# Low halves of the head weights made by GpSimd instead of VectorE, in a two-layer fp32 transformer step on one core

## The chip, the cores and the metric

The kernel runs on one core of a Trainium2 chip. Times are device microseconds (us) of one launch; the kernel before takes 2051.72 us as the median of three runs (2050.86 to 2054.24). Five engines work side by side and meet at semaphores: TensorE (PE) multiplies and transposes, VectorE (DVE) and ScalarE (ACT) work elementwise, GpSimd (POOL) too, and SyncE (SP) issues the DMAs. PEld is TensorE's loading of weights.

## The reference

Two layers on a sequence of 512 tokens of width 2048, batch 1, all in fp32. Each layer is

```
mod = silu(c) @ ada_w[layer] + ada_b[layer]          # shift, scale, gate
h   = rms_norm(x, norm_w[layer]) * (1 + scale) + shift
y   = even_mixer(h) if layer == 0 else odd_mixer(h)
x   = x + gate * y
```

and a last `rms_norm` follows. The even mixer projects `h @ w_in`, then runs, for each of eight heads, a differential attention (two softmaxes, `a = p0 - lam * p1`, block-wise causal over four blocks of 128 queries) and a gated delta rule (causal convolution of four taps, SiLU, normalized q and k, chunks of 64 tokens with a triangular solve and a recurrent state), gates both with `silu(z)` and multiplies with `w_out`. The odd mixer is a sliding-window attention of 32 heads.

## The kernel before

Every large product is made in three passes: a value v is split into hi (v copied into an fp32r tile) and lo = v - hi, and TensorE adds hi*hi, lo*hi and hi*lo in PSUM (L537, L538, L539). The activations stay split in SBUF (`mov_hi`, `mov_lo`, 16 chunks of 128x512). The weights come as 133 column tiles of 128 columns (1 MB each): SyncE loads tile n into `w_raw[n % 2]`, ScalarE writes `w_hi` in four quarters of 128x512 (`split_hi`, L999), VectorE writes `w_lo` in four quarters (`split_lo`, L1341), one tile ahead of TensorE. A quarter of `w_lo` waits for its quarter of `w_hi`; TensorE waits on `w_lo_ok`, which counts all quarters in the order of the tiles, and SyncE reuses a `w_raw` buffer when the four low halves made from it are counted.

Order: a first stage (adaptive norm of layer 0, tiles 0 and 1), the eight heads (tiles 1 to 64, eight a head; TensorE works on tile N_L0 + c while tile N_L0 + c + 1 is split), a tail (the rest of head 7, and the first tiles of `w_out`), then the output of layer 0, the four sliding-window groups and the last output.

A head is written as 64 slots, eight to a tile. In each slot TensorE does 6 matmuls of its column tile (`proj_slot`), and stages of the head stand at given slots in each engine's program: tables `head_stages` and `tail_stages` on each engine. The attention of head h runs in the first slots of head h + 1 (`tail_stages(before)`), beside that head's convolution. Each engine takes its instructions strictly in the order written. On VectorE, an even slot ends with one step of a sum for the later adaptive-norm weights (`ada_slot`, L1367, `ada_acc += silu_c * ada_t`, two SBUF operands of 128x512), an odd slot with one `split_lo`.

The names and lines that the text uses, for block b of the attention: TensorE `scores(b)` (L745) writes two score matrices to PSUM; VectorE `biased(b)` (L1587, then L1592 for the extremes) reads them; ScalarE `exps(b)` (L1120); VectorE `combine(b)` (L1598 to L1601) normalizes and subtracts; TensorE `turn(b)` (L754) transposes. `turn` stands at slots 5, 8, 13 and 18, `combine` one slot earlier. The convolution: ScalarE `to_raw` (L1065) copies a finished projection from PSUM, VectorE `conv` (L1458, three of L1460), ScalarE's tanh (L1071) and VectorE's SiLU (L1471), ScalarE's square (L1075). `conv(h, 1)`'s first two taps stand at slot 16, ahead of `combine(3)`. The triangular inverse begins at slot 32 with L1530 and L1531 on VectorE and L641 on TensorE; its later steps alternate L641 and VectorE's L1542.

GpSimd's program is short: at the very end it scales five of the sixteen output chunks (L1835) while VectorE scales the other eleven (L1825).

Of the kernel before, what the change touches and what calls it, by code (L numbers as in the profile page):

```python
# [7 lines left out]
F32 = mybir.dt.float32  # L8
F32R = mybir.dt.float32r
ALU = mybir.AluOpType  # L10
# [3 lines left out]
P = 128  # L14
# [14 lines left out]
SLOTS = 8  # L29
# [49 lines left out]
def build(nc, t, debug=None):  # L79
    ctx = ExitStack()  # L80
    with ctx:
        def sb(name, shape, dt=F32, where=ctx):
            return where.enter_context(nc.sbuf_tensor(name, shape, dt))

        def sem(name):
            return ctx.enter_context(nc.semaphore(name))
# [5 lines left out]
        w_raw = [sb(f"w_raw{i}", [P, KC * P]) for i in range(2)]  # L92
        w_hi = [sb(f"w_hi{i}", [P, KC * P], F32R) for i in range(2)]
        w_lo = [sb(f"w_lo{i}", [P, KC * P], F32R) for i in range(2)]
# [140 lines left out]
        w_hi_ok = sem("w_hi_ok")  # L235
        w_lo_ok = sem("w_lo_ok")
# [117 lines left out]
        N_BA, N_L0, N_OUT0, N_KV, N_L1, N_OUT1 = 0, 1, 65, 81, 85, 117  # L354
        N_END = 133

        def w_ring(n0):
            return n0 % 2
# [973 lines left out]
        def _(dve):  # L1332
# [3 lines left out]
            def split_lo(n0, m, it, q):  # L1336

                r = w_ring(n0)
                dve.wait_ge(w_hi_ok, it * (4 * m) + (4 * n0 + q + 1))
                c = slice(q * 4 * P, q * 4 * P + 4 * P)  # L1340
                V.tensor_tensor(w_lo[r][:, c], w_raw[r][:, c], w_hi[r][:, c].bitcast(F32), ALU.subtract)\  # L1341
                    .then_inc(w_lo_ok, 1)
# [131 lines left out]
            def z_silu(h, c):  # L1474
                dve.wait_ge(tanh_ok, h * 5 + (3 if c == 3 else 5))
                off = (NH0 if c == 3 else 0) * T
                V.scalar_tensor_tensor(out=res[:, bass.ds(h * T + off, T)], in0=cq[:], scalar=1.0, in1=PJ[w_ring(N_L0 + c)],
                                       op0=ALU.add, op1=ALU.mult).then_inc(silu_ok, 1)
# [125 lines left out]
            def tail_stages(h):  # L1604
                st = {}
                for c in range(1, TT):
                    st.setdefault(SCAN[c][0] - 64, []).append(lambda c=c: new_values(h, c))
                    if c < TT - 1:
                        st.setdefault(SCAN[c][1] - 64, []).append(lambda c=c: new_state(h, c))
                for b in range(TT):  # L1610
                    st.setdefault(DA_S[b], []).append(lambda b=b: biased(h, b))
                    st.setdefault(DA_T[b] - 1, []).append(lambda b=b: combine(h, b))
                st.setdefault(24, []).append(lambda: gated(h, GO, tA, WDN, NH0, grn_ok, gy_ok))
                st.setdefault(29, []).append(lambda: gated(h, OA, pa[1], WSUB, 0, drn_ok, dy_ok))
                return st

            def head_stages(h):
                st = {10: [lambda: conv(h, 0, (0, 1))], 12: [lambda: conv(h, 0, (2, 3))], 14: [lambda: conv_silu(h, 0)],
                      16: [lambda: conv(h, 1, (0, 1))], 17: [lambda: conv(h, 1, (2, 3))], 19: [lambda: conv_silu(h, 1)],
                      20: [lambda: spread_g(h)],  # L1620
                      23: [lambda: norm_mul(h)], 25: [lambda: decay_exponents(h)],
                      27: [lambda: kk_decay(h)], 34: [lambda: qk_decay(h)], 35: [lambda: k_scaled(h, 0)],
                      39: [lambda: k_scaled(h, 1)], 43: [lambda: corner_beta(h)], 31: [lambda: q_decay(h)], 33: [lambda: z_silu(h, 3)],
                      37: [lambda: conv(h, 2, (0, 1))], 41: [lambda: conv(h, 2, (2, 3))], 45: [lambda: conv_silu(h, 2)],
                      I0: [lambda: inverse_start(h)],
                      I0 + 24: [lambda: across(h)], 58: [lambda: u_scaled(h)],
                      SCAN[0][0]: [lambda: new_values(h, 0)], SCAN[0][1]: [lambda: new_state(h, 0)]}
                for l in range(1, 6):
                    st.setdefault(I0 + 4 + 4 * (l - 1), []).append(lambda l=l: inverse_level(h, l))
                return st  # L1630

            def ada_slot(h, s):
                a = s // 2
                kk = a % KC
                dve.wait_ge(in_ada[kk // 2 % 2], h * 128 + (64 * (a // KC) + 16 * (kk // 4 + 1)))
                if kk > 0:
                    dve.wait_ge(ada_used, h * 32 + a)
                else:
                    wait(dve, ada_sum, h * 2 + a // KC)
                ada_tile(kk)  # L1640

            def ada_finish(h, i):
                dve.wait_ge(ada_sum, h * 2 + (1 + i))
                c = bass.ds(h * 8 + (32 + 4 * i), 4)
                V.tensor_tensor(mod[:, c], OA[:, 0:4], ada_b[:, c], ALU.add).then_inc(ada_out, 1)

            def head(h, before=None):
                st = head_stages(h)
                if before is not None:
                    for s, fs in tail_stages(before).items():  # L1650
                        st[s] = fs + st.get(s, [])
                else:
                    for slot, stage in ((9, gates_a), (12, gates_b), (19, gates_c), (21, gates_d)):
                        st[slot] = [stage] + st.get(slot, [])
                for s in range(NC0 * SLOTS):
                    for g in st.get(s, []):
                        g()
                    if s == 32:
                        ada_finish(h, 0)
                    if s % 2 == 0:  # L1660
                        ada_slot(h, s)
                    else:
                        split_lo(N_L0 + s // SLOTS + 1, 8, h, s % SLOTS // 2)
                ada_finish(h, 1)
                z_silu(h, 7)

            head(0)
            for h in range(1, NH0):
                head(h, h - 1)
            tail = tail_stages(NH0 - 1)  # L1670

            def split_y(j):

                k = LATE[j]
                dve.wait_ge(hi_ok, KC + j + 1)
                V.tensor_tensor(mov_lo[:, k * T:k * T + T], res[:, k * T:k * T + T],  # L1676
                                mov_hi[:, k * T:k * T + T].bitcast(F32), ALU.subtract).then_inc(lo_ok, 1)

            for s in range(max(tail) + 1):
                for g in tail.get(s, []):  # L1680
                    g()
                if s < SLOTS - 1:
                    split_y(2 * s)
                    split_y(2 * s + 1)
                if s < SLOTS and s % 2 == 1:
                    split_lo(N_OUT0 + 1, 0, 0, s // 2)
            split_y(KC - 2)
# [140 lines left out]

        @block.gpsimd
        def _(pool):  # L1830
            pool.wait_ge(frs_ok[1], 1)
            pool.wait_ge(fsc_ok, N_POOL)
            for n in range(N_POOL):
                y = res[:, n * T:n * T + T]
                nc.gpsimd.tensor_tensor(y, y, rs2[1][:], ALU.mult).then_inc(po_ok, 1)  # L1835
# [54 lines left out]
```

## Time and profile before

| | |
|---|---|
| median of 3 runs | 2051.72 us |
| the profiled execution: time, span of its instructions | 2052.22 us, 2050.4 us |
| PE busy | 1938.8 us (95%) |
| DVE busy | 1125.7 us (55%) |
| ACT busy | 743.7 us (36%) |
| POOL busy | 6.4 us (0%) |
| mean granted TensorE clock | 0.981 of full speed |
| L1341, the low halves of weights, DVE | 532 instructions, 354.4 us |

A row of the timeline gives an instruction's start and length, the operation, the tile written and those read, and in brackets how long the engine had idled before it and what ended that. A row of a group of instructions gives their number, busy time, mean of one in ns, and the idle time before them. Instructions of one engine overlap a little, so that the next start is often earlier than the end before. Idle time of an engine on which nobody waits costs nothing.

### The profile page before, as it was taken

What the parts mean: (1) busy time and instruction counts of PE and PEld (TensorE: products, weight loads), DVE (VectorE), ACT (ScalarE), POOL (GpSimd) and SP (SyncE); (2) the same over time, 40 slices, a digit from 0 to 9 for tenths busy, and PEclk for the clock granted to TensorE, in tenths of its full rate; (3) what the DMA queues carried; (4) which work ended last, traced back from release to release, by engine and by line L of the source; (5) the groups of instructions that cost most, each with busy time, mean ns of one, the idle gap of its engine ahead of it and who ended that gap; (6) DMA issues with size and microseconds to landing.
All of it is one profiled execution on the core that took longest, in us unless ns stands there. A gap on an engine that the chain in (4) does not pass through costs nothing.

```text
span 2050.4 us, 27204 instructions
## 1 busy us (share of the span) xinstructions
PE 1938.8 (95%) x10990; PEld 1497.7 (73%) x10990; DVE 1125.7 (55%) x2060; ACT 743.7 (36%) x1552; POOL 6.4 (0%) x9
## 2 busy tenths in 40 slices
PE   7889999999999999999999699989999999998996
PEld 1358877778787777877777488877777777776885
DVE  0366675766757667576665533364555445554333
ACT  2453342432425234242333422263444334444221
POOL 0000000000000000000000000000000000000001
PEclk9999999999999999999999899999999999999998
DMA  9854443444443433434442144431222222213233
GB/s 392 351 206 146 141 132 125 134 140 130 132 133 124 155 124 125 154 123 134 127 142 93 57 152 141 139 134 62 82 69 73 77 83 72 78 62 108 106 125 113
DMA packets 58299, 266.20 MB, mean 130 GB/s; under 512 B 6464, under 2 KB 6848, under 8 KB 40640
## 3 DMA queue, kind: packets, MB, share of 16 engines
q1 hardware_dynamic: 58176, 264.48, 38.2%
q8 instruction: 87, 1.43, 0.3%
q14 instruction: 36, 0.29, 0.0%
HBM read 255.54 MB, written 8.91 MB: 129 GB/s over the span
## 4 chain that ended last, share of the span: by engine, by line
PE 84%; DVE 7%; ACT 4%; DMA 3%; issue 1%; SPq 0%; DVEq 0%; ACTq 0%
PE psum L537 23%; PE psum L539 21%; PE psum L538 21%; PE psum L641 3%; PE psum L902 2%; DMA ada_p<-in_ada_first 1%; PE psum L555 1%; PE psum L930 1%; DMA ada_t<-in_ada_first 1%; PE psum L914 1%; DVE ada_acc L1367 1%; PE psum L763 1%; DVE pa L1587 1%; PE psum L745 1%; DMA w_raw<-in_w_pack 1%
## 5 line engine op out<-in xcount | busy, mean ns | idle before, releaser
L537 PE MATMUL psum<-mov_hi,w_hi 128*128 128x512 f32 x2128 | 875.5, 411 | 34.7 <-DVE mov_lo L1676 11.4
L539 PE MATMUL psum<-mov_hi,w_lo 128*128 128x512 f32 x2128 | 837.1, 393 | 0.0
L538 PE MATMUL psum<-mov_lo,w_hi 128*128 128x512 f32 x2128 | 836.1, 393 | 0.0
L537 PEld LDWEIGHTS psum<-mov_hi,w_hi 128*128 128x128 f32 x2128 | 403.0, 189 | 156.7 <-issue 63.2
L1341 DVE TENSOR_TENSOR w_lo<-w_raw,w_hi 128x512 fp32r<-128x512 f32 x532 | 354.4, 685 | 211.2 <-ACT w_hi L999 210.7
L539 PEld LDWEIGHTS psum<-mov_hi,w_lo 128*128 128x128 f32 x2128 | 403.0, 189 | 89.1
L538 PEld LDWEIGHTS psum<-mov_lo,w_hi 128*128 128x128 f32 x2128 | 404.2, 190 | 78.3 <-issue 3.8
L999 ACT ACTIVATE w_hi<-w_raw 128x512 fp32r<-128x512 f32 x532 | 309.1, 621 | 5.0 <-DMA w_raw<-in_w_pack 4.8
L1367 DVE SCALAR_TENSOR_TENSOR ada_acc<-ada_t,silu_c,ada_acc 128x512 f32<-128x512 f32 x240 | 177.6, 740 | 1.1 <-DMA ada_t<-in_ada_late 0.4
L1708 DVE SCALAR_TENSOR_TENSOR res<-psum,mod,xr 128x512 f32<-128x512 f32 x32 | 24.0, 750 | 167.0 <-PE psum L539 167.0
L1268 ACT ACTIVATE pr<-pr,st 128x256 f32<-128x256 f32 x128 | 63.4, 497 | 114.5 <-DVE st L1761 114.5
L1225 ACT ACTIVATE osq<-res 128x512 f32<-128x512 f32 x30 | 19.0, 632 | 230.2 <-DVE res L1708 230.2
L1752 DVE SCALAR_TENSOR_TENSOR pr<-dist,const,psum 128x512 f32<-128x512 f32 x64 | 45.0, 744 | 92.7 <-PE psum L902 92.7
L1102 ACT ACTIVATE AT<-psum 128x256 f32<-128x256 f32 x40 | 15.3, 383 | 179.0 <-PE psum L641 179.0
L1542 DVE TENSOR_TENSOR XX<-XX,psum 128x512 f32<-128x512 f32 x32 | 22.0, 686 | 77.0 <-PE psum L641 77.0
L1126 ACT ACTIVATE AT<-psum 128x128 f32<-128x128 f32 (+3 forms) x32 | 14.0, 438 | 121.9 <-PE psum L754 121.9
L641 PEld LDWEIGHTS psum<-XX,AT 64*64 64x64 f32 x1280 | 44.2, 134 | 14.1 <-issue 14.1
L641 PE MATMUL psum<-XX,AT 64*64 64x64 f32 x1280 | 53.4, 221 | 0.0
L1120 ACT ACTIVATE pa<-pa,stat 128x128 f32<-128x128 f32 (+3 forms) x64 | 35.5, 556 | 46.5 <-DVE stat L1592 46.5
L1263 ACT ACTIVATE q<-psum 128x512 f32<-128x512 f32 x16 | 9.6, 597 | 110.8 <-PE psum L539 110.8
L1276 ACT ACTIVATE prT<-psum 128x896 f32<-128x896 f32 x32 | 29.4, 920 | 52.9 <-PE psum L914 52.9
L902 PE MATMUL psum<-kcur,q 64*128 64x256 f32 x256 | 36.3, 402 | 11.2 <-ACT q L1263 9.0
(264 smaller groups left out, 1618.8 us busy)
## 6 DMA issues: line engine op xcount, KB each, us to landing
w_raw<-in_w_pack SPq DMA_DIRECT2D x133, 1024.0 KB, 5.7
ada_t<-in_ada_late SPq DMA_DIRECT2D x128, 512.0 KB, 3.6
x_in<-in_ada_first SPq DMA_DIRECT2D x32, 512.0 KB, 9.1
ada_t<-in_ada_first SPq DMA_DIRECT2D x16, 512.0 KB, 8.8
ada_p<-in_ada_first SPq DMA_DIRECT2D x16, 512.0 KB, 9.1
res<-in_x_t SPq DMA_DIRECT2D x4, 1024.0 KB, 12.0
xr<-in_x_t SPq DMA_DIRECT2D x16, 256.0 KB, 3.5
x_spill<-res SPq DMA_DIRECT2D x16, 256.0 KB, 6.6
```

The costliest lines, as they stand in the source:

```text
L537: mm(PJ[r], w_hi[r][:, ks], mov_hi[:, kt], start=(j == 0), stop=False)
L538: mm(PJ[r], w_hi[r][:, ks], mov_lo[:, kt], start=False, stop=False)
L539: ins = mm(PJ[r], w_lo[r][:, ks], mov_hi[:, kt], start=False, stop=(j == KC - 1))
L641: ins = mm(out_ap[R[r], c], lhs(r, i, c), rhs(r, i, c), start=True, stop=True)
L902: ins = mm((SA0, SA1)[r][:, n % 2 * 256:n % 2 * 256 + 256], q1[R[r], w * T + n * P:w * T + n * P + P], kcur[R[r], n * P:n * P + 256], star ...
L999: f(w_hi[r][:, c], w_raw[r][:, c], ACT.Copy).then_inc(w_hi_ok, 1)
L1120: f(pa[m][:, 0:E], pa[m][:, 0:E], ACT.Exp, scale=-1.0, bias=stat[:, m:m + 1], accum_out=stat[:, 2 + m:3 + m]).then_inc(da_p, 1)
L1268: f(pr[u % 2][:, n * 256:n * 256 + 256], pr[u % 2][:, n * 256:n * 256 + 256], ACT.Exp, scale=-1.0, bias=st1[u % 2][:, n:n + 1], accum_out= ...
L1276: f(prT[u % 2][:, P:1024], psum[:, 4:6, :].rearrange("p a c -> p (a c)")[:, P:1024], ACT.Copy)\
L1341: V.tensor_tensor(w_lo[r][:, c], w_raw[r][:, c], w_hi[r][:, c].bitcast(F32), ALU.subtract)\
L1367: ins = V.scalar_tensor_tensor(out=ada_acc[:], in0=w, scalar=c, in1=ada_acc[:], op0=ALU.mult, op1=ALU.add)
L1752: V.scalar_tensor_tensor(out=pr[r][:, hf * 512:hf * 512 + 512], in0=dist1[:, hf * 512:hf * 512 + 512], scalar=con("slope1")[:, g * GH + 2 ...
```

## The change

GpSimd gets a loop over the weight tiles 2 to 65 (`N_L0 + 1` to `N_OUT0`), which are split during the heads, with four subtractions each, 256 in all. Each waits for its quarter of `w_hi`; the first also waits for the eight low halves that VectorE still makes for tiles 0 and 1. In the heads VectorE's `split_lo` in the odd slots is gone. From tile 66 on VectorE makes them as before, and in slot 1 of the tail it first waits until GpSimd's last low half is counted.

```diff
@@ VectorE, head(h): slots
                     if s % 2 == 0:
                         ada_slot(h, s)
-                    else:
-                        split_lo(N_L0 + s // SLOTS + 1, 8, h, s % SLOTS // 2)
@@ VectorE, tail after the heads
+                if s == 1:
+                    dve.wait_ge(w_lo_ok, 4 * N_OUT0 + 4)
                 if s < SLOTS and s % 2 == 1:
                     split_lo(N_OUT0 + 1, 0, 0, s // 2)
@@ GpSimd
         def _(pool):
+            for n in range(N_L0 + 1, N_OUT0 + 1):
+                if n == N_L0 + 1:
+                    pool.wait_ge(w_lo_ok, 4 * n)
+                for q in range(4):
+                    pool.wait_ge(w_hi_ok, 4 * n + q + 1)
+                    c = slice(q * 4 * P, q * 4 * P + 4 * P)
+                    nc.gpsimd.tensor_tensor(w_lo[w_ring(n)][:, c], w_raw[w_ring(n)][:, c], w_hi[w_ring(n)][:, c].bitcast(F32),
+                                            ALU.subtract).then_inc(w_lo_ok, 1)
             pool.wait_ge(frs_ok[1], 1)
```

VectorE's order in slots 8 to 12 of a head from the second on: `ada_acc` (L1367) is the sum for the later norms, `ck` the convolution, `stat` and L1598 to L1599 the start of `combine(2)`.

```order
 L1592 TENSOR_REDUCE stat<-pa1 128x1
 L1367 SCALAR_TENSOR_TENSOR ada_acc<-ada_t,silu_c,ada_acc 128x512
-L1341 TENSOR_TENSOR w_lo1<-w_raw1,w_hi1 128x512
 L1458 TENSOR_SCALAR ck<-raw,params 128x512
 L1460 SCALAR_TENSOR_TENSOR ck<-raw,params,ck 128x512
 L1367 SCALAR_TENSOR_TENSOR ada_acc<-ada_t,silu_c,ada_acc 128x512
-L1341 TENSOR_TENSOR w_lo1<-w_raw1,w_hi1 128x512
 L1598 RECIPROCAL stat<-stat 128x2
 L1599 TENSOR_TENSOR stat<-stat,small 128x2
```

Two low halves go from between the block's reductions and `combine(2)`; the other instructions keep their order.

VectorE's order in slots 25 to 32 of the same head, up to the start of the inverse (`XX`, L1531); `pa0` and `pa1` are attention buffers, `AT` holds the matrix to be inverted, and an operand `psum` is read from PSUM.

```order
 L1494 TENSOR_TENSOR pa0<-pa0,const 128x512
-L1341 TENSOR_TENSOR w_lo1<-w_raw1,w_hi1 128x512
 L1367 SCALAR_TENSOR_TENSOR ada_acc<-ada_t,silu_c,ada_acc 128x512
 L1508 TENSOR_TENSOR AT<-psum,pa0 64x256 x2
 L1510 TENSOR_TENSOR AT<-AT,beta 128x256
 L1511 TENSOR_TENSOR tmpQ<-psum,pa0 64x256
-L1341 TENSOR_TENSOR w_lo1<-w_raw1,w_hi1 128x512
 L1367 SCALAR_TENSOR_TENSOR ada_acc<-ada_t,silu_c,ada_acc 128x512
 L1576 SCALAR_TENSOR_TENSOR pa1<-psum,small,pa1 128x512
 L1578 TENSOR_TENSOR res<-res,pa1 128x512
-L1341 TENSOR_TENSOR w_lo1<-w_raw1,w_hi1 128x512
 L1367 SCALAR_TENSOR_TENSOR ada_acc<-ada_t,silu_c,ada_acc 128x512
```

Three low halves are seen to go here; a fourth stands a little ahead of these rows, after L1487 (slot 23), and a fifth behind them, ahead of L1530 (slot 31).

GpSimd's whole program now, with what each row waits for (L1837 is the new loop, L1843 the scaling at the end that was L1835):

```order
L1829 UNCONDITIONAL_BRANCH [waits barrier_Pool_Activation_PE_DVE_SP_gather]
L1837 ISA
L1837 TENSOR_TENSOR w_lo<-w_raw,w_hi 128x512 [waits w_hi_ok,w_lo_ok]
L1837 TENSOR_TENSOR w_lo<-w_raw,w_hi 128x512 [waits w_hi_ok] x255
L1843 TENSOR_TENSOR res<-res,rs 128x512 [waits fsc_ok,frs_ok1]
L1843 TENSOR_TENSOR res<-res,rs 128x512 x4
```

The 256 subtractions stand ahead of the five that were its only work.

## Rows read from the trace of the kernel before

**Rows 1.** Busy time by engine in the head stage (us, busy (instructions))

```profile
core 0: us, PE busy (x) PEld busy (x) DVE busy (x) ACT busy (x) POOL busy (x), PEclk, DMA share, GB/s
160.00:1140.00 980.00, 957.40 (x6245) 758.82 (x6245) 654.59 (x1242) 342.22 (x705) 0.00 (x0) 0.99 0.40 130
```

**Rows 2.** TensorE's waits in the same stretch: us in total, times, longest

```profile
PE psum L754 <- DVE pa L1601: 17.3, 14, 2.2
```

**Rows 3.** Busy time in 10 us around `turn(3)`, heads 1 and 3

```profile
266.00:276.00 10.00, 7.87 (x39) 6.33 (x37) 8.08 (x15) 3.01 (x7) 0.00 (x0) 0.83 0.63 211
...
519.00:529.00 10.00, 7.87 (x46) 6.32 (x45) 9.35 (x17) 4.61 (x10) 0.00 (x0) 1.00 0.61 195
```

**Rows 4.** Groups of VectorE's instructions in the head stage

```profile
L1341 DVE TENSOR_TENSOR w_lo<-w_raw,w_hi 128x512 fp32r<-128x512 f32 x249 | 170.5, 685 | 64.3 <-ACT w_hi L999 64.0
L1367 DVE SCALAR_TENSOR_TENSOR ada_acc<-ada_t,silu_c,ada_acc 128x512 f32<-128x512 f32 x229 | 169.4, 740 | 0.6
L1542 DVE TENSOR_TENSOR XX<-XX,psum 128x512 f32<-128x512 f32 x32 | 22.0, 686 | 77.0 <-PE psum L641 77.0
```

**Rows 5.** The end: GpSimd's timeline; the group of VectorE's instructions beside it

```profile
2036.82 6.16 POOL L1835 TENSOR_TENSOR res<-res,rs 128x512 f32<-128x512 f32 x5 [2036.38 <-ACTq L81]
...
L1825 DVE SCALAR_TENSOR_TENSOR res<-res,params,psum 128x512 f32<-128x512 f32 x11 | 7.3, 743 | 3.1 <-ACT psum L1327 3.1
```

**Rows 6.** VectorE's timeline in slots 11 to 17 of head 2

```profile
383.74 0.68 DVE L1341 TENSOR_TENSOR w_lo<-w_raw,w_hi 128x512 fp32r<-128x512 f32 x1
384.34 0.16 DVE L1598 RECIPROCAL stat<-stat 128x2 f32<-128x2 f32 x1
...
385.19 0.62 DVE L1601 SCALAR_TENSOR_TENSOR pa<-pa,stat 128x384 f32<-128x384 f32 x1
...
390.34 0.68 DVE L1341 TENSOR_TENSOR w_lo<-w_raw,w_hi 128x512 fp32r<-128x512 f32 x1
390.94 0.68 DVE L1471 SCALAR_TENSOR_TENSOR ck<-tmpK,ck 128x512 f32<-128x512 f32 x1
...
392.20 0.68 DVE L1341 TENSOR_TENSOR w_lo<-w_raw,w_hi 128x512 fp32r<-128x512 f32 x1
392.94 0.49 DVE L1458 TENSOR_SCALAR cq<-raw,params 128x512 f32<-128x512 f32 x1
...
395.83 0.75 DVE L1601 SCALAR_TENSOR_TENSOR pa<-pa,stat 128x512 f32<-128x512 f32 x1
```

**Rows 7.** ScalarE's timeline in the same slots

```profile
381.38 1.14 ACT L999 ACTIVATE w_hi<-w_raw 128x512 fp32r<-128x512 f32 x2
...
391.29 0.61 ACT L999 ACTIVATE w_hi<-w_raw 128x512 fp32r<-128x512 f32 x1
...
392.34 0.57 ACT L1065 ACTIVATE raw<-psum 128x512 f32<-128x512 f32 x1
392.81 0.61 ACT L999 ACTIVATE w_hi<-w_raw 128x512 fp32r<-128x512 f32 x1
```

**Rows 8.** TensorE's timeline there: `turn(2)` and `turn(3)`

```profile
385.86 0.55 PE L754 MATMUL psum<-const,pa 128*128 128x128 f32 x3 [0.33 <-DVE pa L1601]
...
396.64 1.11 PE L754 MATMUL psum<-const,pa 128*128 128x128 f32 x4 [2.13 <-DVE pa L1601]
```

**Rows 9.** Timelines of ScalarE, VectorE and TensorE up to slot 32

```profile
413.21 0.61 ACT L999 ACTIVATE w_hi<-w_raw 128x512 fp32r<-128x512 f32 x1
...
414.21 0.62 ACT L999 ACTIVATE w_hi<-w_raw 128x512 fp32r<-128x512 f32 x1
...
419.50 1.68 ACT L999 ACTIVATE w_hi<-w_raw 128x512 fp32r<-128x512 f32 x3
...
426.35 0.42 DVE L1531 TENSOR_TENSOR XX<-AT,const 128x256 f32<-128x256 f32 x1
...
427.19 0.68 PE L641 MATMUL psum<-const,XX 64*64 64x64 f32 x16
```

**Rows 10.** VectorE's timeline at the end of head 2

```profile
486.77 0.68 DVE L1341 TENSOR_TENSOR w_lo<-w_raw,w_hi 128x512 fp32r<-128x512 f32 x1
...
490.14 0.69 DVE L1477 SCALAR_TENSOR_TENSOR res<-cq,psum 128x512 f32<-128x512 f32 x1 [1.96 <-ACT cq L1082]
```

## The prediction

> **What bounds the kernel now.** I first read the busy times of the head stage alone: TensorE is busy 957.4 of 980 us [rows 1]. So the heads are TensorE's own work, and a change on other engines can take away at most the 22.6 us in which it idles there, or add to them. Next, who makes it wait: of that idle time 17.3 us, in 14 pieces of up to 2.2 us, stand before the transposes of L754 (`turn`), and VectorE's L1601 (the end of `combine`) ends them [rows 2]. These are two pieces in each of seven heads. In the head at 380 to 400 us they are 0.33 us before the three transposes of block 2 and 2.13 us before the four of block 3 [rows 8]. After the longer piece the granted clock is affected in some heads: a stretch of 10 us around it shows 0.83, that is some 1.7 us at full speed lost to the level of 1.2 GHz, in four of the seven heads, and 1.00 in the other three [rows 3] (one row of each kind). VectorE's own low halves, 249 in this stage at 685 ns, wait 64.0 us for ScalarE's high halves; VectorE waits further 77.0 us for TensorE before 32 instructions of the inverse, 2.4 us each [rows 4]. VectorE is not full, but around slots 8 to 18 and 23 to 32 of a head it runs without a gap (none of its instructions in [rows 6] shows idle time before it), and there TensorE depends on it.
>
> **What the change removes.** 256 low halves leave VectorE. One costs it 0.60 us from its start to the next instruction's (383.74 to 384.34) [rows 6], so 154 us of its queue. What that is worth is decided at three places of a head, and I work them out on the head at 380 us, first as if GpSimd disturbed nobody.
> (a) Block 2, slots 9 to 12: two low halves stand ahead of `combine`, which ends at 385.19 + 0.62 = 385.81. Without them it ends at 384.6. TensorE is there at 385.86 - 0.33 = 385.53, so the whole 0.33 us goes and 0.9 us of room is left.
> (b) Block 3: this chain is not VectorE's alone. `conv` of the next column tile (392.94) waits for ScalarE's copy of the projection (392.34 + 0.57 = 392.91), stands in front of `combine`, and holds it up until 395.83 + 0.75 = 396.58 [rows 6, 7]. Between `conv` and `combine` there is no low half to take out. The two in front of it (390.34, 392.20) only bring forward the SiLU at 390.94, and by that ScalarE's square in front of the copy, at most by the 0.60 us of one of them. So 0.6 us of the 2.13 goes, and 1.5 us stays.
> (c) Slots 23 to 32: five low halves go, 3.0 us, but TensorE did not wait here; VectorE ended at 426.35 + 0.42 = 426.77 and L641 began, without idle time, at 427.19 [rows 9]. Nothing is gained; there is 0.42 us of room.
> That makes -0.9 us a head.
>
> **What it adds.** GpSimd does the same subtraction in 6.16 / 5 = 1.23 us [rows 5], 256 times 1.23 = 315 us in some 980 us; each quarter is read by TensorE one column tile later, and a tile is (519 - 266) / 2 / 8 = 15.8 us [rows 3], so its slowness alone is hidden with more than 13 us to spare. The weight load that reuses the buffer comes later by some 0.6 us a tile; its room is the same tile. The added wait (VectorE, tail slot 1, with a weight tile's low halves and the split of the last heads' outputs queued behind it) asks for GpSimd's last four. In a steady head the last low half ends at 486.77 + 0.68 = 487.45, GpSimd's would end 0.6 us later, and VectorE goes on to the next head only at 490.14 [rows 10]: covered, cost 0; uncovered, one GpSimd instruction.
> The open term is what a GpSimd instruction does to VectorE while both work in SBUF. No row of before shows it: the only overlap is at the end, where VectorE's eleven instructions read one operand from PSUM and take 743 ns, beside five of GpSimd [rows 5], no longer than its other instructions of three operands. Nearly all of VectorE's head instructions at (a) to (c) read two SBUF operands (the sums of `ada_acc`, `conv`, `combine`). The hold-up b of one by one GpSimd instruction lies between 0 and 1.23 us; I exclude a gain below zero because GpSimd's work frees nothing that VectorE reads or writes there.
> With b per collision: (a) ScalarE ends two high halves at 382.5 [rows 7], both ready while VectorE is in `conv` ahead of `combine`, so `combine` ends at 384.6 + 2b. (b) one high half (392.81) is ready inside the chain from `conv` to `combine`: -0.6 + b, and another (391.29) just ahead of it, which may take the 0.6 back. (c) Five high halves (413.21, 414.21 and three from 419.50) [rows 9] are ready inside the stretch: 5b - 3.0 - 0.42 if none lies beside VectorE's instructions that read PSUM (L1576, L1493, L1508, L1511 stand there), 3b - 3.42 if two do. At b = 0.6 us the three places give -0.1, 0 and 0: that is the break-even point, half of a GpSimd instruction.
> I take b = 1.23, the upper end. The nearest row, with one SBUF operand, would put it near zero; but that row lacks the very thing in question, a second SBUF operand, and GpSimd's need of 1.23 us where VectorE needs 0.60 makes a collision dearer than what was removed. [...]
> The sum at b = 1.23: (a) 384.6 + 2.46 - 385.53 = 1.53 instead of 0.33, so +1.2. (b) TensorE's arrival and the chain both shift by that; +1.23 for the one collision inside, the 0.6 taken back by the one ahead: +1.2. (c) between 3 x 1.23 - 3.42 = 0.3 and 5 x 1.23 - 3.42 = 2.7, taken at 1.0. Together 3.4 us a head, 23.8 us in seven heads (the first has no attention of a head before it). Clock: three heads kept it full after waits of 2.1 us; with waits of 3.3 us I let half of them lose 1.7 us, +2.6. In the inverse 2.4 us of room before each step takes one collision [rows 4]: 0. Made against the profiled execution, 2050.4 us of span in 2052.2, that is 2052.2 + 26.4 = 2078.6; the median of the three runs is 0.5 lower: 2078. Its own ends: b = 0.9 gives +0.5, +0.3, 0.3, 1.1 us a head, 2060; all of (c) and 1.5 at (b), where the one ahead reaches into the chain, give 5.4 a head, with three clock losses 2095.
>
> **Rivals.** *No hold-up.* GpSimd and VectorE pass each other; then -0.9 us in seven heads, -6.4, and up to four clock losses of 1.7 us shrink with the shorter wait; with one of them, 2044 (2039 to 2047). For it: the undisturbed 743 ns. Against it: that row has no second SBUF operand. It decides as long as b stays under some 0.5 us. *VectorE keeps its turn.* Collisions exist, but back-to-back VectorE instructions are not interrupted, and GpSimd slips in beside those that read PSUM or where VectorE idles; b is then about half and the places cancel: 2051 (2047 to 2058). For it: GpSimd has 13 us to spare, so nothing forces it in. Against it: VectorE's gap-free stretches are the ones in which the high halves come. *GpSimd starves.* If VectorE holds it up until one quarter takes over 15.8 / 4 = 3.95 us, TensorE waits for the low halves at each tile; at 5 us, 64 x (20 - 15.8) = +269, 2320 us. Against it: VectorE is busy 654.6 of 980 us before, 154 of which go [rows 1].
>
> **How the numbers follow.** Hold-up in full 0.55, 2078; no hold-up 0.27; VectorE keeps its turn 0.15; starving 0.03. A difference of 0.2%, 4 us, is what a measurement of this kernel can tell. Faster takes nearly all of the second and some of the third: 0.28; same takes most of the third and the edge of its neighbours: 0.16; slower the rest, 0.56. The range reaches from the middle of the second case to the top of the first, 2042 to 2094; the likeliest case alone is 2060 to 2095.
>
> **What would show it.** GpSimd has 256 more instructions of about 1.23 us, longer where they wait. If b is real, VectorE's instructions with two SBUF operands (L1367 at 740 ns, L1460) have a longer mean in the heads, while L1587 and L1592 keep theirs. TensorE's idle time before L754 grows from 17.3 to some 34 us, and a new wait stands before L641 at slot 32. Wrong: L1367 at 740 ns and less idle time before L754 means no hold-up; idle time before L537 that GpSimd ends means starving.

## The result and the profile after

The changed kernel takes 2081.89 us (median of four runs, 2076.77 to 2084.71) against 2051.29 us of the kernel before beside it (median of four): a ratio of 1.0148, 95% interval 1.0135 to 1.0162. It is slower by 1.5%; 2078 was forecast. The profiled execution took 2076.77 us, with a span of 2075.0. The granted clock of the four runs was 0.979, 0.975, 0.977 and 0.978, in the order of 2076.77, 2084.71, 2082.39 and 2081.38 us: 0.004 of some 2080 us is 8.3 us, about the 7.9 us between the first two.

TensorE's waits in the heads of the changed kernel (us in total, times, longest), to be laid beside [rows 2]:

```profile
PE psum L754 <- DVE pa L1601: 29.3, 14, 3.3
PE psum L641 <- DVE XX L1531: 5.3, 7, 0.8
```

The wait for `combine` grew from 17.3 to 29.3 us, and a new one stands before the inverse at slot 32. That is 12.0 + 5.3 = 17.3 us of the span's 24.6. VectorE's whole load fell all the same; busy time from 160 to 1130 us, before and after:

```profile
160.00:1130.00 970.00, 948.63 (x6202) 752.20 (x6202) 644.80 (x1218) 337.73 (x694) 0.00 (x0) 0.99 0.41 132
160.00:1130.00 970.00, 933.88 (x6090) 738.67 (x6089) 576.39 (x949) 327.43 (x672) 335.71 (x241) 0.99 0.41 131
```

Low halves of 168.4 us (246 of 685 ns) are gone from there, but VectorE's busy time fell by 68.4 us only: what is left on it became some 100 us longer. So the loss is not one of VectorE's total; it lies in where the longer instructions stand. VectorE's groups in the heads after, which answer to [rows 4], and GpSimd's:

```profile
L1367 DVE SCALAR_TENSOR_TENSOR ada_acc<-ada_t,silu_c,ada_acc 128x512 f32<-128x512 f32 x229 | 203.8, 890 | 3.6 <-DVE ada_acc L1367 0.5
L1542 DVE TENSOR_TENSOR XX<-XX,psum 128x512 f32<-128x512 f32 x32 | 22.0, 687 | 124.8 <-PE psum L641 124.8
L1500 DVE TENSOR_TENSOR qg<-cq,gB 128x512 f32<-128x512 f32 x8 | 13.1, 1640 | 0.0
L1837 POOL TENSOR_TENSOR w_lo<-w_raw,w_hi 128x512 fp32r<-128x512 f32 x245 | 342.0, 1407 | 645.4 <-ACT w_hi L999 645.4
```

L1367 has a mean of 890 ns instead of 740; L1542, which reads PSUM, keeps 687. GpSimd's subtraction has a mean of 1407 ns, where a single row of it further down has 1.28 to 1.30 us: it is held up as well. (The 1.23 us of [rows 5] are from one start to the next.) Where a VectorE instruction is caught is seen in head 2, at `combine(2)` (start us, length):

```profile
387.13 0.75 DVE L1460 SCALAR_TENSOR_TENSOR ck<-raw,params,ck 128x512 f32<-128x512 f32 x1
387.91 1.66 DVE L1367 SCALAR_TENSOR_TENSOR ada_acc<-ada_t,silu_c,ada_acc 128x512 f32<-128x512 f32 x1
389.50 0.15 DVE L1598 RECIPROCAL stat<-stat 128x2 f32<-128x2 f32 x1
389.68 1.05 DVE L1599 TENSOR_TENSOR stat<-stat,small 128x2 f32<-128x2 f32 x1
390.77 0.42 DVE L1600 TENSOR_SCALAR pa<-pa,stat 128x384 f32<-128x384 f32 x1
391.23 0.62 DVE L1601 SCALAR_TENSOR_TENSOR pa<-pa,stat 128x384 f32<-128x384 f32 x1
```

GpSimd beside it, two subtractions in one row:

```profile
387.52 3.20 POOL L1837 TENSOR_TENSOR w_lo<-w_raw,w_hi 128x512 fp32r<-128x512 f32 x2 [1.62 <-ACT w_hi L999]
```

The two take 3.20 us where two alone take 2.46. They alternate with VectorE: L1460, which had begun before, keeps its length; L1367 is 0.92 us longer; the second subtraction goes on until 390.72, and L1599, two elements a partition and 0.16 us before, takes 1.05 and ends at 390.73. `combine(2)` ends at 391.85, and TensorE waits for it and, a block later, for `combine(3)`; this answers to [rows 8], and L641 to [rows 9]:

```profile
391.90 0.55 PE L754 MATMUL psum<-const,pa 128*128 128x128 f32 x3 [0.94 <-DVE pa L1601]
...
403.80 0.66 PE L754 MATMUL psum<-const,pa 128*128 128x128 f32 x4 [3.25 <-DVE pa L1601]
...
435.25 0.68 PE L641 MATMUL psum<-const,XX 64*64 64x64 f32 x16 [0.76 <-DVE XX L1531]
```

Instead of 0.33, 2.13 and 0: 0.94, 3.25 and 0.76 us. The second is followed by the lower clock; 10 us around `turn(3)` of heads 1 and 2, with head 1's slot 32 between them, as in [rows 3]:

```profile
271.00:281.00 10.00, 7.15 (x42) 6.03 (x43) 8.26 (x13) 4.95 (x8) 2.39 (x2) 1.00 0.46 160
303.00:313.00 10.00, 9.28 (x63) 7.45 (x64) 4.76 (x10) 2.53 (x5) 2.81 (x3) 0.83 0.56 197
401.00:411.00 10.00, 7.20 (x35) 6.22 (x36) 8.21 (x13) 3.40 (x7) 1.27 (x1) 0.83 0.51 156
```

Heads 2 to 7 all show 0.83 after block 3 (six rows like the last); in head 1 the fall comes at slot 32. So each of the seven heads loses some 1.7 us; before, four did. Over the whole span the loss is (1 - 0.979) x 2075.0 = 43.6 us instead of (1 - 0.981) x 2050.4 = 39.0, so 4.6 us more; with the 17.3 us of waits that makes 21.9 of the 24.6. The rest is not assigned.

### The profile page after: what moved, and what is told of

It reads as the page before. It is cut to its first block, busy times and chain, and to the rows that moved or that the text cites. A ratio compares the mean times of both kernels' runs of the same rounds, so it can differ in the third digit from the quotient of the medians.

```text
span 2075.0 us, 27198 instructions
## 1 busy us (share of the span) xinstructions
PE 1947.9 (94%) x10990; PEld 1504.6 (73%) x10990; DVE 1072.5 (52%) x1804; ACT 744.1 (36%) x1552; POOL 364.2 (18%) x265
## 4 chain that ended last, share of the span: by engine, by line
PE 77%; DVE 12%; ACT 5%; DMA 3%; issue 2%; SPq 0%; DVEq 0%; ACTq 0%
PE psum L537 21%; PE psum L539 20%; PE psum L538 20%; PE psum L641 3%; DVE ada_acc L1367 3%; PE psum L902 2%; DMA ada_p<-in_ada_first 1%; PE psum L930 1%; DMA ada_t<-in_ada_first 1%; PE psum L555 1%; PE psum L914 1%; PE psum L763 1%; DVE pa L1587 1%; PE psum L745 1%; DVE cq L1460 1%
## 5 line engine op out<-in xcount | busy, mean ns | idle before, releaser
L1837 POOL TENSOR_TENSOR w_lo<-w_raw,w_hi 128x512 fp32r<-128x512 f32 x256 | 357.8, 1409 | 785.6 <-ACT w_hi L999 785.5
L1341 DVE TENSOR_TENSOR w_lo<-w_raw,w_hi 128x512 fp32r<-128x512 f32 x276 | 179.3, 687 | 142.5 <-ACT w_hi L999 142.4
L1367 DVE SCALAR_TENSOR_TENSOR ada_acc<-ada_t,silu_c,ada_acc 128x512 f32<-128x512 f32 x240 | 216.5, 902 | 4.3 <-DVE ada_acc L1367 0.5
L1843 POOL TENSOR_TENSOR res<-res,rs 128x512 f32<-128x512 f32 x5 | 6.2, 1258 | 917.4 <-ACT rs L1328 917.4
L1542 DVE TENSOR_TENSOR XX<-XX,psum 128x512 f32<-128x512 f32 x32 | 22.0, 687 | 124.8 <-PE psum L641 124.8
L1102 ACT ACTIVATE AT<-psum 128x256 f32<-128x256 f32 x40 | 15.4, 384 | 186.2 <-PE psum L641 186.2
L641 PEld LDWEIGHTS psum<-XX,AT 64*64 64x64 f32 x1280 | 44.2, 134 | 14.2 <-issue 14.2
L641 PE MATMUL psum<-XX,AT 64*64 64x64 f32 x1280 | 53.4, 221 | 0.0
```

The lines of the kernel that those rows point to most:

```text
L641: ins = mm(out_ap[R[r], c], lhs(r, i, c), rhs(r, i, c), start=True, stop=True)
L1367: ins = V.scalar_tensor_tensor(out=ada_acc[:], in0=w, scalar=c, in1=ada_acc[:], op0=ALU.mult, op1=ALU.add)
L1837: nc.gpsimd.tensor_tensor(w_lo[w_ring(n)][:, c], w_raw[w_ring(n)][:, c], w_hi[w_ring(n)][:, c].bitcast(F32), ALU.subtract).then_inc(w_lo_o ...
```

## The experiments

The theory: a GpSimd instruction that reads SBUF makes VectorE's next two-operand instruction wait for it, one for one. The rival: the loss comes from handing the low halves to another engine. Each ratio is to the kernel before, run on the same chip.

**One column instead of 512.** GpSimd keeps every wait and count; the low halves of the heads' weights are not made.

```diff
-                    c = slice(q * 4 * P, q * 4 * P + 4 * P)
+                    c = slice(q * 4 * P, q * 4 * P + 1)
```

> The changed kernel with GpSimd subtracting one column of each quarter instead of 512, so that the low halves of the heads' weights are left out but every wait and count stays. Hold-up theory (a GpSimd instruction that reads SBUF makes VectorE's next instruction with two SBUF operands wait for its end): almost nothing is held, VectorE is relieved of its low halves, so the first rival's sum holds: 0.9 us a head less than the kernel before, 2044 us (2039 to 2049); L1367 back at 740 ns, TensorE's wait before L754 at 10 to 12 us, none before L641. Rival (the loss comes from handing the low halves over to another engine: later counts, later weight loads, longer semaphore paths): these all stay, so 2065 us or more.

Measured: 2043.1 us, ratio 0.9959 (0.9944 to 0.9975). Its waits in the heads and its group of L1367:

```profile
PE psum L754 <- DVE pa L1601: 12.9, 7, 1.8
...
L1367 DVE SCALAR_TENSOR_TENSOR ada_acc<-ada_t,silu_c,ada_acc 128x512 f32<-128x512 f32 x227 | 168.4, 742 | 3.6 <-DVE ada_acc L1367 0.5
```

Seven pieces are left, those of block 3; block 2 has none. The hand-over alone makes the kernel faster, so the loss is not in it. This is also close to the time that the change would have had if nobody were held up. TensorE's wait is a little longer than the 10 to 12 us expected: the relief at block 3 is 0.29 us a head, not 0.6. There VectorE now waits for ScalarE's copy of the projection:

```profile
L1458 DVE TENSOR_SCALAR cq<-raw,params 128x512 f32<-128x512 f32 x7 | 3.4, 487 | 8.8 <-ACT raw L1065 8.8
```

**Zeros instead of a subtraction.** As much is written, nothing is read.

```diff
-                    nc.gpsimd.tensor_tensor(w_lo[w_ring(n)][:, c], w_raw[w_ring(n)][:, c], w_hi[w_ring(n)][:, c].bitcast(F32),
-                                            ALU.subtract).then_inc(w_lo_ok, 1)
+                    nc.gpsimd.memset(w_lo[w_ring(n)][:, c].bitcast(F32), 0.0).then_inc(w_lo_ok, 1)
```

> The changed kernel with GpSimd writing zeros to each quarter instead of subtracting: it writes as much SBUF but reads none, and the low halves of the heads' weights are left out. Hold-up through reads: VectorE is not held, L1367 stays at 740 ns, 2044 us (2039 to 2049) as with one column. Rival (any GpSimd instruction of that size holds VectorE, writes too): L1367 well above 740 ns, waits before L754 of 17 us and more, 2055 to 2080 us by the length of the instruction, which no row shows.

Measured: 2040.77 us, ratio 0.9949 (0.9934 to 0.9964).

```profile
L1837 POOL MEMSET w_lo<- 128x512 f32 x243 | 127.7, 527 | 815.0 <-ACT w_hi L999 815.0
...
L1367 DVE SCALAR_TENSOR_TENSOR ada_acc<-ada_t,silu_c,ada_acc 128x512 f32<-128x512 f32 x228 | 169.1, 741 | 3.6 <-DVE ada_acc L1367 0.5
```

Writes of 527 ns leave L1367 alone. (They do not leave every instruction alone; see the last section.) They are shorter than the subtraction, which this run does not separate from the lack of reading; the copy further down does.

**GpSimd's work added, none taken from VectorE.**

```diff
+            again = Chain(pool, sem("again"))
+            for n in range(N_L0 + 1, N_OUT0 + 1):
+                for q in range(4):
+                    pool.wait_ge(w_hi_ok, 4 * n + q + 1)
+                    again(nc.gpsimd.tensor_tensor(spare[:], const[:, 0:T], const[:, T:2 * T], ALU.subtract))
```

> The kernel before with all low halves on VectorE, and GpSimd besides doing 256 subtractions of two constant 128x512 pieces into a spare buffer that nobody reads, each released by the same high half. Hold-up theory: VectorE loses 0.9 to 1.0 us for each collision and gets nothing back: at block 2 about 2.1 us of wait instead of 0.33, at block 3 3.2 to 3.5 instead of 2.13, at slot 32 2 to 4 us instead of none; 5 to 7 us a head and the clock loss in three more heads: 2090 to 2106 us, so slower than the changed kernel. Rival (the loss comes from the hand-over of the low halves): work that nobody waits for costs nothing, 2051 us.

Measured: 2145.13 us, ratio 1.0456 (1.0439 to 1.0473): 93 us slower, about twice what the theory gave, by work that nobody waits for. The rival is out. Its group of VectorE's sums and TensorE's waits up to 1130 us (its lines are one higher):

```profile
L1368 DVE SCALAR_TENSOR_TENSOR ada_acc<-ada_t,silu_c,ada_acc 128x512 f32<-128x512 f32 x213 | 206.5, 969 | 0.6
...
PE psum L755 <- DVE pa L1602: 38.0, 21, 3.4
PE psum L642 <- DVE XX L1532: 18.9, 6, 3.2
PE psum L607 <- ACT tmpQ L1076: 5.9, 1, 5.9
```

Three waits a head before `turn` instead of two (the third, before block 1, is 0.3 us) and some 3.2 us at slot 32: (38.0 - 17.3) / 7 + 18.9 / 6 = 6.1 us a head, inside the 5 to 7 expected. What was underrated is the clock: 0.964 over the span, (1 - 0.964) x 2141.6 - 39.0 = 38 us more, where three more heads, some 5 us, were expected. The clock takes nearly as much as the waits (38.0 + 18.9 + 5.9 - 17.3 = 45.5). The single wait of 5.9 us and the rest of the span's 91.2 us have no cause assigned.

**Combine(3) ahead of the convolution's taps, in the kernel before.** It tests step (b).

```diff
-                    st.setdefault(DA_T[b] - 1, []).append(lambda b=b: combine(h, b))
+                    st.setdefault(DA_T[b] - (1 if b < 3 else 2), []).append(lambda b=b: combine(h, b))
```

> The kernel before with one thing moved on VectorE: combine(3) at slot 16 instead of 17, so that it stands ahead of the convolution's first two taps that wait for ScalarE's copy of the projection. It tests step (b) of the prediction, that this chain and not VectorE's load sets the wait before block 3. If so, combine ends at some 394 us in the head at 380 us, where TensorE comes at 394.5: 2.1 us in each of seven heads go, and the clock losses of 1.7 us in four heads: 2030 us (2027 to 2037). Rival (VectorE's load or the softmax's exponentials set it): 0 to 0.6 us a head, 2046 to 2051 us.

Measured: 2032.93 us, ratio 0.9903 (0.9882 to 0.9925): faster than both kernels. TensorE's wait in the heads and head 2's `turn(2)` and `turn(3)`:

```profile
PE psum L754 <- DVE pa L1601: 2.4, 7, 0.3
...
381.98 0.55 PE L754 MATMUL psum<-const,pa 128*128 128x128 f32 x3 [0.34 <-DVE pa L1601]
390.64 0.66 PE L754 MATMUL psum<-const,pa 128*128 128x128 f32 x4
```

Block 3's wait is gone with all low halves on VectorE, so it was set by the convolution's taps that stood ahead of `combine(3)`. This run alone does not tell what holds the taps, since the move also puts VectorE's own work on them behind `combine(3)`. The one-column run does: with the low halves gone, VectorE idles there for ScalarE's copy (8.8 us in seven heads) and 1.84 of the 2.13 us stay. So it is the chain through the copy, as step (b) had it, and not the low halves.

**The same move in the changed kernel.** The same line is edited.

> The changed kernel with combine(3) moved to slot 16, ahead of the convolution's first taps. If GpSimd's hold-up is one for one and 0.9 us, combine(3) starts about 3 us ahead of TensorE, takes 1.65 us and one collision, and the wait before block 3 (3.25 us in each of seven heads) and its clock loss (1.7 us) go, while 0.94 us before block 2 and 0.76 us before slot 32 stay: 2081.9 - 22.8 - 11.9 = 2047 us (2042 to 2052), some 10 us above the same move without the change (2033). Rival (GpSimd's hold-ups pile up wherever combine stands, because its instructions get in between any two of VectorE's): the wait stays over 1.5 us, 2060 us or more.

Measured: 2053.35 us, ratio 1.0004 (0.9993 to 1.0015): just above the range, and 20 us above the same move without the change, of which 15.4 us are TensorE's waits (12.6 and 5.2 before L754 and L641, less 2.4). VectorE and then GpSimd at `combine(3)`:

```profile
396.62 0.16 DVE L1598 RECIPROCAL stat<-stat 128x2 f32<-128x2 f32 x1
396.82 0.16 DVE L1599 TENSOR_TENSOR stat<-stat,small 128x2 f32<-128x2 f32 x1
397.01 1.57 DVE L1600 TENSOR_SCALAR pa<-pa,stat 128x512 f32<-128x512 f32 x1
398.62 1.74 DVE L1601 SCALAR_TENSOR_TENSOR pa<-pa,stat 128x512 f32<-128x512 f32 x1
```

```profile
397.01 1.29 POOL L1837 TENSOR_TENSOR w_lo<-w_raw,w_hi 128x512 fp32r<-128x512 f32 x1 [7.31 <-ACT w_hi L999]
398.53 1.28 POOL L1837 TENSOR_TENSOR w_lo<-w_raw,w_hi 128x512 fp32r<-128x512 f32 x1 [0.23 <-ACT w_hi L999]
```

Two collisions, not one: L1600 is 1.08 us longer than its 0.49 and L1601 0.99 us longer than its 0.75, and 0.86 us of wait is left before block 3. The expectation counted one, and by its theory L1600 would not have been caught, as it reads one SBUF operand only; the last section takes this up. One GpSimd instruction held one of VectorE's both times.

**One operand read instead of two.** GpSimd copies the raw weights; the high half is not subtracted from the low halves of the heads' weights.

```diff
-                    nc.gpsimd.tensor_tensor(w_lo[w_ring(n)][:, c], w_raw[w_ring(n)][:, c], w_hi[w_ring(n)][:, c].bitcast(F32),
-                                            ALU.subtract).then_inc(w_lo_ok, 1)
+                    nc.gpsimd.tensor_copy(w_lo[w_ring(n)][:, c], w_raw[w_ring(n)][:, c]).then_inc(w_lo_ok, 1)
```

> The changed kernel with GpSimd copying each quarter of the raw weights (one SBUF operand read) instead of subtracting, so the low halves of the heads' weights are wrong by leaving the high half in. If what holds VectorE is GpSimd's reading for as long as its instruction lasts, the hold-up is that of a shorter instruction: with a copy of some 0.7 us about 0.4 us a collision, below the break-even of about 0.6, so 2044 to 2052 us. Rival (one operand read is not enough, GpSimd must read two): L1367 at 740 ns and 2041 us as with the zeros. Rival (a fixed price for each GpSimd instruction that reads): as the changed kernel, 2075 us and more.

Measured: 2052.23 us, ratio 0.9998 (0.9986 to 1.0010), at the top of the theory's range.

```profile
PE psum L754 <- DVE pa L1601: 16.5, 7, 2.4
...
L1837 POOL CAST w_lo<-w_raw 128x512 fp32r<-128x512 f32 x243 | 159.7, 669 | 794.8 <-ACT w_hi L999 794.8
...
L1599 DVE TENSOR_TENSOR stat<-stat,small 128x2 f32<-128x2 f32 x28 | 9.1, 327 | 1.0
```

The copy lasts 669 ns, little more than the zeros' 527, but L1599 goes from 160 to 327 ns on average, which the zeros left at 161. Reading is what holds VectorE's two-operand instructions, and one operand read by GpSimd is enough. With half the length the time is the kernel before's, and TensorE's waits are about the same (16.5 us, 17.3 before): block 2's have gone and block 3's have grown to 2.36. So the break-even point, forecast at half a GpSimd instruction, is near where it was put.

**One low half behind combine(2), with the first move.**

```diff
                     if s % 2 == 0:
                         ada_slot(h, s)
-                    else:
+                        if s == 12:
+                            split_lo(N_L0 + 2, 8, h, 1)
+                    elif s != 11:
```

> The kernel before with combine(3) at slot 16 and, besides, VectorE's low half of slot 11 put behind combine(2), at the end of slot 12. Step (a) says that the two low halves ahead of combine(2) set its 0.33 us of wait; one of them behind it is 0.6 us, so TensorE's waits before L754 vanish in the heads (2.4 us in all, against the kernel with the first move alone): 2030 us (2027 to 2034), a difference from that kernel at the edge of what can be measured, but plain in the waits. Rival (the wait before block 2 has another cause): 0.33 us stays in each head.

Measured: 2033.92 us, ratio 0.9911 (0.9893 to 0.9928), the same as with the first move alone.

```profile
PE psum L754 <- DVE pa L1601: 4.1, 7, 0.6
...
379.25 0.49 PE L754 MATMUL psum<-const,pa 128*128 128x128 f32 x3
388.40 0.66 PE L754 MATMUL psum<-const,pa 128*128 128x128 f32 x4 [0.59 <-DVE pa L1601]
```

The wait before block 2 vanishes, as step (a) says, but TensorE then comes earlier to block 3 and VectorE, with the same work, does not: 0.59 us of wait appears there, where the first move alone left none. The expectation that the waits before L754 vanish missed: in all they grow from 2.4 to 4.1 us, and the gain is more than given back five slots later.

## Why the prediction was right

**The mechanism was.** The likeliest case, a hold-up of VectorE that outweighs its relief, happened, at the three places named. The one column (ratio 0.9959) and the added work (1.0456) show both halves apart: relieved, VectorE makes the kernel 0.4% faster; held up, it makes it 4.6% slower.

**The size of b** was under the forecast: 0.92 and 0.89 us in the rows at `combine(2)`, 1.0 to 1.1 at `combine(3)` of the fifth experiment, instead of the whole 1.23, which no run shows. Part of GpSimd's instruction has often passed before VectorE's asks. VectorE also goes on before GpSimd's row ends: in the fifth experiment both start at 397.01, and L1600 is 1.08 us longer where GpSimd's row has 1.29.

**(a)** was forecast at +1.2 us and measured at 0.94 - 0.33 = +0.61. With the measured hold-up the forecast's own formula gives nearly that: 384.6 + 0.92 + 0.89 - 385.53 = 0.88 us of wait.

**(b)** was forecast at +1.2 us and measured at 3.25 - 2.13 = +1.12. The collision inside the chain is there, 1.73 - 0.75 = 0.98 us, and the one ahead reaches into it by 0.63 - 0.49 = 0.14; VectorE, then GpSimd, in the changed kernel:

```profile
398.99 0.63 DVE L1458 TENSOR_SCALAR cq<-raw,params 128x512 f32<-128x512 f32 x1 [1.26 <-ACT raw L1065]
399.65 1.73 DVE L1460 SCALAR_TENSOR_TENSOR cq<-raw,params,cq 128x512 f32<-128x512 f32 x1
...
398.03 1.30 POOL L1837 TENSOR_TENSOR w_lo<-w_raw,w_hi 128x512 fp32r<-128x512 f32 x1 [7.32 <-ACT w_hi L999]
399.55 1.28 POOL L1837 TENSOR_TENSOR w_lo<-w_raw,w_hi 128x512 fp32r<-128x512 f32 x1 [0.22 <-ACT w_hi L999]
```

But the relief of 0.6 us that this step also counted was not there to be had. It was to come through the SiLU and ScalarE's square. ScalarE's rows, two of the kernel before and two of the changed one:

```profile
389.86 0.72 ACT L1120 ACTIVATE pa<-pa,stat 128x512 f32<-128x512 f32 x1 [1.94 <-DVE stat L1592]
392.34 0.57 ACT L1065 ACTIVATE raw<-psum 128x512 f32<-128x512 f32 x1
...
395.91 0.72 ACT L1120 ACTIVATE pa<-pa,stat 128x512 f32<-128x512 f32 x1 [1.94 <-DVE stat L1592]
398.38 0.57 ACT L1065 ACTIVATE raw<-psum 128x512 f32<-128x512 f32 x1
```

From the first exponential to the copy ScalarE works without a gap in both, 2.48 and 2.47 us: the square does not wait for the SiLU, and the low half ahead of the SiLU delays nothing. What released the exponentials is VectorE's reduction (L1592), which stands ahead of both low halves. In the forecast's sum the 0.6 was taken back by a second collision, so the error fell out of it.

**(c)** was forecast at +1.0 us, between 0.3 and 2.7, and measured at +0.76. All five collisions happened, and the five instructions held (L1578, L1367, L1578, L1367, L1500) are 4.4 us longer together; the forecast's formula would give 4.4 - 3.42 = 1.0. The prediction calls this stretch free of gaps; VectorE idles 0.79 us in it, up to 413.86, for a high half.

**The sum** was 3.4 us a head and is 2.49, 17.3 us in all instead of 23.8. The over-sized term is b, in (a) most of all. At b = 0.9, close to what was measured, the forecast's own lower end had 1.1 us a head and 2060: too little, because there it let the 0.6 us of relief at (b) stand and took 0.3 at (c). Without that relief, and with all five collisions at (c), b = 0.9 gives 0.5 + 0.9 + 1.1 = 2.5 in the sum, close to what was measured.

**The clock** made up for part of it: half of three heads were to lose 1.7 us more, and all three did; over the span 4.6 us instead of 2.6. For the profiled execution the sum gave 2052.2 + 26.4 = 2078.6, and it took 2076.8. That this is so close is luck: the waits are 6.5 us less than forecast, the clock takes 2.0 more, and 2.7 have no cause assigned. The other runs are 5 to 8 us longer at a lower clock, beyond what the forecast counted, and lift the median to 2081.9.

**The rival "no hold-up"** was priced at 2044; one column gives 2043.1. **"VectorE keeps its turn"** is out: at `combine(2)` GpSimd got in between back-to-back instructions of VectorE, ahead of a small one too. **"GpSimd starves"** is out: its mean rose to 1407 ns only, and TensorE never waited for a low half of GpSimd's.

**What was to be seen:** L1367 rose to 890 ns and L1587 and L1592 kept their means (743 and 678 ns for 128x512), as said; L1460 rose only where the high halves of slot 16 fall (1079 ns for `cq`, 750 and 748 for `ck` and `cv`). The wait before L641 is there; the one before L754 was to grow to some 34 us and grew to 29.3, by the smaller b. The Trainium skill, "SBUF — State Buffer", section "Who interferes with whom", says that a VectorE instruction with two SBUF inputs contends with a GpSimd instruction that reads SBUF, and not with one that only writes it. The trace agrees with both: L1367 at 890 ns beside the subtractions, at 741 beside the zeros.

## What to carry to other kernels

Work that goes from VectorE to GpSimd is not off VectorE's path when it reads SBUF: a VectorE instruction that meets it can be held for nearly GpSimd's whole instruction. Count these hold-ups where another engine waits for VectorE, and move the work only if they are less than what is taken away there. The total does not tell: here VectorE's load fell by 68 us and the kernel became slower. Before offloading an engine, ask whether its load or a chain through another engine sets the wait; here one stage moved up by one slot gave 0.97% (0.75 to 1.18%) with nothing offloaded. A wait of TensorE costs more than its length when the clock falls after it, here some 1.7 us each time.

## What the runs showed of the hardware that was not expected

Not only instructions with two SBUF operands were held up. A copy and a multiplication by a column, both with one SBUF operand and fp32, were too; VectorE's groups in the changed kernel:

```profile
L1482 DVE COPY gB<-gate_g 128x512 f32<-128x512 f32 x7 | 10.5, 1506 | 0.0
L1600 DVE TENSOR_SCALAR pa<-pa,stat 128x256 f32<-128x256 f32 x7 | 8.9, 1275 | 0.3
L1592 DVE TENSOR_REDUCE stat<-pa 128x1 f32<-128x512 f32 x14 | 8.9, 678 | 0.0
```

They took 418 and 353 ns before; the reduction, also with one SBUF operand, kept its 679. The two that are held are the ones that run faster than the others: 418 and 486 ns for 128x512 where a reduction takes 679. The section of the Trainium skill named above says that copies and tensor_scalar can run in a two-port mode and then contend, and that a reduction never contends on this chip; an instruction with at most one SBUF input is free of GpSimd only outside that mode. The rows agree; that these two run in such a mode here is read from their speed alone. The forecast had reckoned with two SBUF operands only.

For such an instruction it is not GpSimd's reading alone that counts. With the zeros, which GpSimd only writes, the copy is longer too:

```profile
L1482 DVE COPY gB<-gate_g 128x512 f32<-128x512 f32 x7 | 5.2, 737 | 0.0
```

It goes from 418 to 737 ns, while L1367 stays at 741 there. With one column it takes 424. So a GpSimd instruction that only writes SBUF is harmless to VectorE's two-operand instructions, but not to such a copy.

How often the clock fell after `turn(3)` went with the length of TensorE's wait there: in six of seven heads after 3.25 us, in five with GpSimd's copy (2.36), in four after 2.13, in two with one column (1.84) and in none with the zeros (12.7 / 7 = 1.81).
